# Two transformer layers on one core: the opening's weight splits, the norms' factors, the gathers' order and the table loads moved

### Which function is being tuned?

```python
def rms_norm(x, g):
    return x * rsqrt(mean(x * x, -1) + EPS) * g

# first layer
proj = rms_norm(x, ln1_g) @ w_in                   # opening: norm, then q, k, v
...                                                # window attention, gated delta rule
x = x + concat(attn, dn) @ w_out                   # output projection
h = rms_norm(x, ln2_g)
logits = h @ [router_group_w, router_expert_w]     # router, 8 + 64 columns
x = x + sum over 2 of 64 experts of gate * ((silu(h @ w_gate[e]) * (h @ w_up[e])) @ w_down[e])

# second layer
proj = rms_norm(x, norm_mix_g) @ w_in2
...                                                # mLSTM, short convolution, stick-breaking attention
x = x + merged @ w_out2                            # output projection
h2 = rms_norm(x, norm_mlp_g)
x = x + square(relu(h2 @ w_up2)) @ w_down2         # MLP, width 4096
out = rms_norm(x, norm_final_g)
```

### What was edited?

- Opening: unit 0 is split between the root and the evictions, unit 1 in the projection's stage. Four matmuls on `x`, whose result nobody reads, run as soon as its first part has landed.
- Table loads: `preload_act_table_set` places the load of ScalarE's table for the square root at given points.
- Norms behind the two output projections (`n2`, `h3`): `x` is transposed without the factor, its first half within the projection, ahead of the last unit (`turned_inside`), the second half behind it (`turned_rest`). The factor is formed later (`late_factor`): the router's logits are multiplied by it at their eviction, and the MLP's output by its square, as relu then square lets it through.
- Gathers: two of the four loads of `w_in2` that stood among the last stores of the experts are started once the third token tile is gathered. TensorE runs 22 matmuls whose result nobody reads in `combine`.
- Some buffers of the gated norm and the squares change their place.

```diff
+    def turned_inside(tag, gain, stat, sq):
+        s_t, s_h = local(f"{tag}_it"), local(f"{tag}_ih")
+        ready = Stream.left["dve"] + 2
+        def pe_also(pe, j):
+            if j == 3:
+                pe.wait_ge(evac["dve"], ready)
+                for c in range(KT // 2):
+                    for tt in range(TT):
+                        last = nc.tensor.transpose(PS[:, 4 + c, tt * P:(tt + 1) * P], x[:, tt, c * P:(c + 1) * P], ident)
+                    last.then_inc(s_t, 1)
         def act_also(act, st, j, left):
             if j == 2:
+                for c in range(KT // 2):
+                    act.wait_ge(s_t, c + 1)
+                    nc.scalar.activation(act_hi[:, c, :], PS[:, 4 + c, :], ACT.Copy, scale=col(gain, c)).then_inc(s_h, 1)
                 act.wait_ge(evac["dve"], left)
...
+        def dve_also(dve, st, j, left):
+            if j == 2:
+                for c in range(KT // 2):
+                    dve.wait_ge(s_h, c + 1)
+                    nc.vector.scalar_tensor_tensor(act_lo[:, c, :], PS[:, 4 + c, :], col(gain, c), act_hi[:, c, :].bitcast(F32), ALU.mult, ALU.subtract)
...
+    def turned_rest(tag, gain):
...
+        def pe_part(pe):
+            for c in range(H):
+                for tt in range(TT):
+                    last = nc.tensor.transpose(PS[:, c, tt * P:(tt + 1) * P], x[:, tt, (H + c) * P:(H + c + 1) * P], ident)
+                last.then_inc(s_t, 1)
...
+    def late_factor(tag, stat, sq):
...
+        def act_part(act, st):
+            act_squares(act, s_sq)
+            root_act(act)
+        def dve_part(dve, st):
+            dve_squares(dve, st)
+            dve.wait_ge(s_sq, 1)
+            st.then(nc.vector.tensor_tensor(stat[:, 0, 2:4], stat[:, 0, 2:4], stat[:, 1, 2:4], ALU.add))
+            root_dve(dve, st)
...
@@ turn_normalised, used by n1 and h2
             root_act(act)
+            if first_unit:
+                split_hi(act, 0, 0, 1)
...
                 V.tensor_scalar(by[:, tt, :], ident, stat[:, 2, tt:tt + 1], None, ALU.mult).then_inc(s_dg, 1)
+            if first_unit:
+                split_lo(dve, 0, 0)
...
+    def first_pe(pe):
+        pe.wait_ge(s_x[0], 16)
+        for _ in range(4):
+            nc.tensor.matmul(PS[:, 7, :], x[:, 0, 0:P], x[:, 0, 0:512], start=True, stop=True)
+    with together():
+        add_stage(sp=first_sp, pe=first_pe)
+        turn_normalised("n1", "ln1", stat_1, turn_1, first_act, first_dve, 2, True)
...
+    with together():
+        add_stage(act=lambda act, st: split_hi(act, 1, 1, 1), dve=second_split_dve)
+        dense("qkv", halves(w_in, 0, 6), "token", qkv_out, "act", pool_part=qkv_pool)
...
@@ normalise, for the heads of q, k and of the delta rule
+            if not loaded:
+                nc.scalar.preload_act_table_set("sqrt_and_others")
...
@@ experts, the last stores
-                for _ in range({0: 2, 2: 2}.get(e % 4, 0)):
+                for _ in range({0: 2}.get(e % 4, 0)):
...
@@ combine
             sp.drain().then_inc(s_go, 1)
+            sp.wait_ge(s_gather[2], 32)
+            for i in (2, 3):
+                load_unit(sp, ml_first + i, ml_first + i, ("p (c n) -> p c n", dict(c=KT)), slabs(w_in2, 0, RAW)[i].rearrange("(c p) n -> p c n", p=P))
...
+            nc.scalar.preload_act_table_set("sqrt_and_others")
...
+        def pe_part(pe):
+            for _ in range(22):
+                nc.tensor.matmul(PS[:, 7, :], ident, consts[:, 0:4, :].rearrange("p a b -> p (a b)"), start=True, stop=True)
...
@@ behind the second output projection
-    turn_normalised("h3", "mlp2", stat3, turn3, *last_squares(stat3, sq_h3))
+    turned_rest("h3", "mlp2")
...
@@ mlp
-                            nc.vector.tensor_tensor(x[:, t, f], x[:, t, f], PS[:, 4 * p + 2 * k:4 * p + 2 * k + 2, :], ALU.add).then_inc(s_add, 1)
+                            for i in (2 * k, 2 * k + 1):
+                                last = nc.vector.scalar_tensor_tensor(x[:, i, f], PS[:, 4 * p + i, :], factor2[:, i:i + 1], x[:, i, f], ALU.mult, ALU.add)
+                            last.then_inc(s_add, 1)
```

More of the change, by code:

```diff
@@ L428, in transposes, with normalise @@
         add_stage(pe=pe_part, act=act_part, dve=dve_part)
-    def normalise(tag, src, dst, ss, inv, width, scratch, eps_scale=None, extra=1.0):
+    def normalise(tag, src, dst, ss, inv, width, scratch, eps_scale=None, extra=1.0, loaded=False):
         groups = src.shape[1]
@@ L478, in square_of_x @@
         return nc.scalar.activation(sq[:, tt, s], x[:, tt, s], ACT.Square, accum_out=stat[:, half, tt:tt + 1])
-    def squares_between(stat, sq):
+    def turned_inside(tag, gain, stat, sq):
[8 more added lines that the diff above has]
+                    last.then_inc(s_t, 1)
         def act_also(act, st, j, left):
             if j == 2:
+                for c in range(KT // 2):
+                    act.wait_ge(s_t, c + 1)
+                    nc.scalar.activation(act_hi[:, c, :], PS[:, 4 + c, :], ACT.Copy, scale=col(gain, c)).then_inc(s_h, 1)
                 act.wait_ge(evac["dve"], left)
@@ L489, in act_also @@
                     square_of_x(stat, sq, tt, 1)
-        return act_also
+        def dve_also(dve, st, j, left):
[3 more added lines that the diff above has]
+                    nc.vector.scalar_tensor_tensor(act_lo[:, c, :], PS[:, 4 + c, :], col(gain, c), act_hi[:, c, :].bitcast(F32), ALU.mult, ALU.subtract)
+        return dict(pe_also=pe_also, act_also=act_also, dve_also=dve_also)
+    def turned_rest(tag, gain):
+        s_t, s_h = local(f"{tag}_rt"), local(f"{tag}_rh")
+        H = KT // 2
+        def pe_part(pe):
[4 more added lines that the diff above has]
+        def act_part(act, st):
+            for c in range(H):
+                act.wait_ge(s_t, c + 1)
+                nc.scalar.activation(act_hi[:, H + c, :], PS[:, c, :], ACT.Copy, scale=col(gain, H + c)).then_inc(s_h, 1)
+        def dve_part(dve, st):
+            for c in range(H):
+                dve.wait_ge(s_h, c + 1)
+                nc.vector.scalar_tensor_tensor(act_lo[:, H + c, :], PS[:, c, :], col(gain, H + c), act_hi[:, H + c, :].bitcast(F32), ALU.mult, ALU.subtract)
+        add_stage(pe=pe_part, act=act_part, dve=dve_part)
     def last_squares(stat, sq):
@@ L505, in dve_joins, with inverse_root @@
         st.then(nc.vector.tensor_tensor(stat[:, 0, 0:2], stat[:, 0, 0:2], stat[:, 1, 0:2], ALU.add))
-    def inverse_root(tag, stat):
+    def inverse_root(tag, stat, loaded=False):
         s_var, s_std = local(f"{tag}_var"), local(f"{tag}_std")
@@ L520, in inverse_root, with act_part, dve_part, turn_normalised @@
         return by_act, by_dve
-    def turn_normalised(tag, gain, stat, by, act_squares=None, dve_squares=None, n_act=0):
+    def late_factor(tag, stat, sq):
+        s_sq = local(f"{tag}_lsq")
+        act_squares, dve_squares, _ = last_squares(stat, sq)
+        root_act, root_dve = inverse_root(tag, stat)
+        def act_part(act, st):
+            act_squares(act, s_sq)
+            root_act(act)
+        def dve_part(dve, st):
+            dve_squares(dve, st)
+            dve.wait_ge(s_sq, 1)
+            st.then(nc.vector.tensor_tensor(stat[:, 0, 2:4], stat[:, 0, 2:4], stat[:, 1, 2:4], ALU.add))
+            root_dve(dve, st)
+        add_stage(act=act_part, dve=dve_part)
+    def turn_normalised(tag, gain, stat, by, act_squares=None, dve_squares=None, n_act=0, first_unit=False):
         s_sq, s_dg, s_t, s_h = (local(f"{tag}_{n}") for n in ("sq", "dg", "t", "h"))
-        root_act, root_dve = inverse_root(tag, stat)
+        root_act, root_dve = inverse_root(tag, stat, not act_squares)
         def act_part(act, st):
@@ L590, in first_dve, with second_split_dve @@
         st.wait()
[L592 to L598, removed]
+    def first_pe(pe):
[5 more added lines that the diff above has]
+        turn_normalised("n1", "ln1", stat_1, turn_1, first_act, first_dve, 2, True)
+    def second_split_dve(dve, st):
+        split_lo(dve, 1, 1)
         nc.vector.tensor_copy(token_u[:, :], cols[:, COLS["token"]:COLS["token"] + TT])
[L601 to L604, removed]
     q_tok = at("q_tok", o_b, [P, TT, 512])
@@ L636, in qkv_pool @@
         pool.dma_start(v_rows.rearrange("(t p) d -> p t d", p=P), v_tok[:, :, :]).then_inc(s_v[0], 16)
-    dense("qkv", halves(w_in, 0, 6), "token", qkv_out, "act", pool_part=qkv_pool)
+    with together():
+        add_stage(act=lambda act, st: split_hi(act, 1, 1, 1), dve=second_split_dve)
+        dense("qkv", halves(w_in, 0, 6), "token", qkv_out, "act", pool_part=qkv_pool)
     small_uses.append("ab")
@@ L648, in load_small, with small_product @@
         add_stage(pool=lambda pool, st: pool.dma_start(w_f32[:, :, :], w_dram).then_inc(s_small, 16))
-    def small_product(tag, w_f32, w_hi, w_lo, w_rows, n, dst, between=lambda: None):
+    def small_product(tag, w_f32, w_hi, w_lo, w_rows, n, dst, between=lambda: None, factor=None):
         landed = (small_uses.index(tag) + 1) * 16
@@ L665, in dve_later @@
             dve.wait_ge(s_p, 2)
```

(54 more changed lines are left out.)

### What does the profiler show before the change?

The page is one execution under the profiler, slowest core; times in us unless marked ns, Lnnn a source line. Parts: engine busy times, 40 slices in busy tenths (PEclk is TensorE's granted clock), DMA queues, the critical chain, the costliest instruction groups (busy, mean ns, idle before and its releaser), DMA issues.

```text
span 2682.7 us, 34161 instructions
## 1 busy us (share of the span) xinstructions
PE 2428.2 (91%) x13056; PEld 2066.1 (77%) x13056; DVE 1388.8 (52%) x1611; ACT 1136.3 (42%) x1393; POOL 348.2 (13%) x190
## 2 busy tenths in 40 slices
PE   6898599786899999998599789999999998899998
PEld 5667498766889999997488668888887667788886
DVE  2345567635799889998322442263222544333333
ACT  3344555332677777776223321212223751322222
POOL 0100011000445555552100000000000000000000
PEclk9899799997999999999799999999998999999999
DMA  5201000110799999998332023323330003223230
GB/s 206 94 17 47 1 1 1 59 72 0 275 362 375 377 377 380 379 382 316 111 112 79 1 92 97 94 94 95 94 106 5 1 31 127 71 94 96 94 102 37
DMA packets 145193, 359.01 MB, mean 134 GB/s; under 512 B 6620, under 2 KB 82524, under 8 KB 128448
## 3 DMA queue, kind: packets, MB, share of 16 engines
q1 hardware_dynamic: 142736, 346.64, 36.3%
q0 software_dynamic: 2352, 10.89, 1.1%
HBM read 337.57 MB, written 19.93 MB: 133 GB/s over the span
## 4 chain that ended last, share of the span: by engine, by line
PE 78%; DVE 8%; issue 5%; DMA 4%; ACT 3%; ACTq 1%; POOL 0%; DVEq 0%; POOLq 0%; SPq 0%
PE PS L332 22%; PE PS L1811 9%; PE PS L349 9%; PE PS L2636 6%; PE PS L2651 6%; PE PS L1797 5%; PE PS L1183 4%; DMA raw<-in_w_down 3%; DVE wlo L256 2%; PE PS L2433 2%; PE PS L2450 2%; PE PS L554 1%; PE PS L2474 1%; PE PS L1655 1%; ACT whi L249 1%
## 5 line engine op out<-in xcount | busy, mean ns | idle before, releaser
L256 DVE TENSOR_TENSOR wlo<-raw,whi 128x2048 fp32r<-128x2048 f32 x246 | 588.3, 2392 | 646.2 <-ACT whi L249 645.6
L249 ACT ACTIVATE whi<-raw 128x2048 fp32r<-128x2048 f32 x246 | 470.6, 1914 | 537.0 <-PE PS L332 171.6
L332 PE MATMUL PS<-act_hi,whi 128*128 128x512 f32 x688 | 268.2, 390 | 2.8 <-DVEq L2751 2.0
L332 PE MATMUL PS<-act_hi,wlo 128*128 128x512 f32 x688 | 267.7, 389 | 0.0
L332 PE MATMUL PS<-act_lo,whi 128*128 128x512 f32 x688 | 267.7, 389 | 0.0
L1775 POOL TENSOR_TENSOR st_lo<-sorted_h,st_hi 128x512 fp32r<-128x512 f32 x64 | 190.9, 2983 | 11.6 <-POOL st_hi L1772 11.6
L256 DVE TENSOR_TENSOR wlo_x<-raw,whi_x 128x2048 fp32r<-128x2048 f32 x64 | 147.2, 2299 | 24.6 <-ACT whi_x L249 24.3
L1811 PE MATMUL PS<-whi,st_hi 128*128 128x256 f32 x520 | 153.3, 295 | 6.9 <-POOL st_lo L1775 6.9
L332 PEld LDWEIGHTS PS<-act_hi,whi 128*128 128x128 f32 x688 | 129.1, 188 | 30.0 <-ACTq L2751 3.0
L332 PEld LDWEIGHTS PS<-act_hi,wlo 128*128 128x128 f32 x688 | 129.1, 188 | 26.9
L332 PEld LDWEIGHTS PS<-act_lo,whi 128*128 128x128 f32 x688 | 129.1, 188 | 26.9
(11 more groups left out here) (560 smaller groups left out, 5266.7 us busy)
## 6 DMA issues: line engine op xcount, KB each, us to landing
raw<-in_w_up SPq DMA_DIRECT2D x80, 1024.0 KB, 6.6
raw<-in_w_down SPq DMA_DIRECT2D x80, 1024.0 KB, 6.9
raw<-in_w_in SPq DMA_DIRECT2D x66, 1024.0 KB, 5.2
raw<-in_w_gate SPq DMA_DIRECT2D x64, 1024.0 KB, 7.2
y_sorted<-y_sb SPq DMA_DIRECT2D x64, 256.0 KB, 6.4
raw<-in_w_out SPq DMA_DIRECT2D x8, 1024.0 KB, 5.1
raw<-in_w_ml SPq DMA_DIRECT2D x4, 1024.0 KB, 5.3
raw<-in_w_sc SPq DMA_DIRECT2D x4, 1024.0 KB, 5.1
```

The costliest lines, as they stand in the source:

```text
L249: nc.scalar.activation(parts(u, wide)[0], raw[:, raw_slot(u), :], ACT.Copy).then_inc(hi_ready, 1)
L256: nc.vector.tensor_tensor(lo, raw[:, raw_slot(u), :], hi.bitcast(F32), ALU.subtract).then_inc(lo_ready, 1)
L332: last = nc.tensor.matmul(ps[:, m, :], a, b, start=(c == 0 and k == 0), stop=(c == KT - 1 and k == 2))
```

### What were the times without the change?

| what | value |
|---|---|
| median of 3 runs | 2686.05 us |
| lowest, highest | 2680.74, 2687.09 us |
| profiled execution, its own time | 2684.51 us |
| its span in the profile | 2682.7 us |
| mean granted TensorE clock | 0.955 of full speed |
| TensorE matmul busy | 2428.2 us, 91% |
| VectorE busy | 1388.8 us, 52% |
| ScalarE busy | 1136.3 us, 42% |
| GpSimd busy | 348.2 us, 13% |
| chain that ended last | PE 78%, DVE 8%, issue 5%, DMA 4%, ACT 3% |

### What happened to the run time?

Run time went down by 0.81%.

The changed kernel takes 2664.14 us (median of 4 runs, 2660.40 to 2666.80) against 2686.57 us for the kernel before: 22.4 us less. The ratio is 0.9919, with a 95% interval from 0.9904 to 0.9935. The profiled execution took 2660.4 us, its span is 2658.5 us, and its mean granted TensorE clock is 0.960 where it was 0.955.

A forecast was written before the change was run, and what follows sets the result against it. TensorE was taken to hold the chain outside the seams, so seam losses should leave the total almost whole. 8 + 8 + 5 + 5 - 1 = 25 us gave 2661; predicted 2660.5 us, range 2650 to 2671.

The forecast's parts named there:

- the seams: Stretches between long products, where TensorE is idle or on short dependent work; predicted to lose 8 + 8 + 5 + 5 us.
- extra costs: MLP's last eviction in two operations 0.3 us, table loads already there 1.3, hidden loads giving perhaps 1 back; net 1 in sum.
- Opening: Before the first projection: earlier weight splits let it start at about 24.9 instead of 30.43; with faster transposes, 8 us saved.
- The step that named the split as what the projection waits for: First projection matmul waits until 30.43 for both units' splits, begun at 23.80 behind the last eviction; could start about 24.9.
- The early matmuls: Four at the kernel's start may raise TensorE's clock before the 10.20 us transposing block, whose full-clock work takes about 7.
- Experts' end: Gathers behind the experts: 4 to 5 us less, earlier last store 1, table load 1.3, warm clock 2; counted as 8.
- Second output projection: From its end to the MLP, 19.0 us: squares, root and diagonals (3.5) go, half the 9.54 block moves inside; 5 saved.
- the transposes inside the projection: Half of the 9.54 us block moved into the second output projection, still paid for as plain transposes, perhaps 3.6 us a half.
- Router's norm: Same form as the norm behind the second output projection; router's weight split and product also get input earlier; 5 us saved.
- Explicit table loads: Requested where the table is already there: cost 1.3 us at query and key norms; small hidden loads give perhaps 1 back.
- The MLP's last eviction in two operations: At the MLP's end, splitting its last eviction into two operations was put at a cost of 0.3 us.
- The strongest way to a slower time: Deferred weight loads and 22 idle matmuls delay next layer's projection; other norms' table loads cost 1.3 each; ending near 2696.

### Why was the prediction right, and where it was not?

The prediction was that the seams lose 26 us and extra costs take back 1, for 2660.5 us in a range of 2650 to 2671. Measured were 2664.1 us and a gain of 22.4. The direction and the main mechanism were right. By the profiles the four seams lost 30.5 us, more than the 26 that were counted, and the costs were far larger than the 1. That the total still came out 3.6 us from the forecast is in part luck, as the two errors have opposite signs.

The main cause of the outcome is work taken out from between long products, where TensorE had waited for ScalarE and VectorE. Its largest part is the two norms behind the output projections: with these two alone put back as before, the kernel took 2679.8 us, 15.6 more than the changed one, and the two seams 14.3 more. Second is the opening: with both weight splits alone put back behind the evictions it took 2670.1, 6.0 more, and 5.7 of that stand in the opening itself. Third is the order of gathers and weight loads: with the two loads put back among the last stores it took 2673.3, 9.2 more, but of that only 3.3 are the later landing of the gather; the rest is, as far as the profiles tell, the clock, with 2.1 in the block behind the gathers and 2.9 in the MLP's first matmuls. Against these stand four table loads, which cost 5 to 6 us.

Point by point:

- *Opening, 8 us*, for weight splits that no longer wait behind the last eviction, and four early matmuls that warm the clock. It gave 9.35. The step that named the split as what the projection waits for was right: it started at 23.67 instead of 30.43 us. The rest was not in the sum. An idle stretch of 7.26 us ahead of the projection had let the clock fall to 1.2 GHz (0.50 in the windows view), and with 1.64 us it stayed at 2.4. The Trainium skill, "TensorE: Matmul & The Clock Gate", "The HAM clock gate", says that the clock falls when TensorE idles and rises with sustained work; at this place the traces agree, with 0.50 behind 7.26 us of idle time and 1.00 behind 1.64. The early matmuls were given more credit than they earned: the transposing block, put at about 7 us instead of 10.2, took 8.91, as the clock fell again ahead of it, and without them the opening took only 0.6 us more.
- *Experts' end, 8 us*, for gathers that share the memory path with less, a hidden table load and a warm clock. In this profile it gave 7.4: 4.3 from the store and the gathers, 1.3 from the table load, 1.8 from the block. The first two are as argued, but for one point: the gather that the adds wait for last is the sixth of eight, where the prediction took it for the last. The block's 1.8 was put down to the 22 idle matmuls and is not theirs: the same block took 9.0 to 10.3 us in four other profiles that have them, and 8.9 in one without. With it goes part of the gain: the seam took 44.1 us in the changed kernel, but 45.9, 48.8 and 48.8 in three other profiles that leave everything in it as it is there, against 51.5 before.
- *Second output projection, 5 us*, for squares, root and diagonals that go and a block of which half moves into the projection. It gave 7.5. The term that was mis-sized is the transposes inside the projection: put at about 3.6 us, they took 1.75, or 0.11 us each, at a granted clock of 1.00 (2.4 GHz). The 16 behind it, after 4.4 us of idle time, began at 0.50 and took 3.5.
- *Router's norm, 5 us*, for the same form. It gave 6.3. The router's product began 8.7 us sooner after the projection's end (11.8 instead of 20.5), of which 3.6 was paid for within the projection: 1.75 for the transposes, the rest for a start at the lower clock. The product itself took 6.95 us instead of 8.30. A new wait shows: the router's weights, whose load starts with the stage, now come last, at 595.4 us, half a microsecond behind the last eviction at 594.9.
- *Explicit table loads, a cost of 1.3 us at the query and key norms, with about 1 given back by hidden ones.* This is the step that failed. With the explicit loads in the head norms and the gated norm alone taken out, the kernel took 2658.2 us, 5.9 less. With them alone put into the kernel before, it took 2690.2 instead of 2684.9. Four such loads stand at the start of a stage, ahead of the squares that VectorE waits for. One was not needed, as the table was there. The other three had stood behind the squares, where VectorE's sums hid most of them. The prediction had named this, loads in other norms that each cost 1.3 on the path, but only as a part of its way to a slower time, and left it out of the sum. The Trainium skill, "ScalarE: Activation LUTs", "What ACT_TABLE_LOAD costs", gives 1283 ns for a load and 1380 ns for a drain; the traces show the 1.28 us, with the next operation 0.01 us behind it and no such drain.
- *The MLP's last eviction in two operations, a cost of 0.3 us.* From the MLP's first matmul to the end it is 360.13 instead of 360.02 us: at most this cost, and too small to tell from these profiles.
- *The strongest way to a slower time* had two parts. The table loads on the path came about. The projection held up by late weight loads and idle matmuls did not: the second layer's first projection ran as before (32.9 us for its first 144 matmuls in both).

The single reversals (15.6, 9.2 and 6.0 us more, and 5.9 less without the table loads) sum to 24.9 us, not 22.4; as the clock is granted at other places in each kernel, they need not add up.

What is left over are stretches that the change does not touch. The experts took 4.7 us less in the changed kernel's profile. But over the eight profiles of this study that stretch lies between 645.6 and 651.5 us in no order that follows any part of the change: 650.4 with the head table loads alone taken out, 645.6 with the idle matmuls alone taken out. The stick-breaking stretch, from the second layer's feature projections to the third branch's product, took 5.2 us more. There the granted clock fell once more in the changed kernel. In its windows view:

```profile
2052.00:2060.00 8.00, 7.13 (x40) 6.17 (x38) 0.00 (x0) 1.86 (x2) 0.00 (x0) 1.00 0.00 0
2060.00:2068.00 8.00, 7.54 (x21) 5.46 (x21) 0.00 (x0) 2.61 (x5) 0.00 (x0) 0.55 0.01 2
2068.00:2076.00 8.00, 8.00 (x24) 4.86 (x24) 4.53 (x7) 3.42 (x5) 0.00 (x0) 0.59 0.00 0
```

In the kernel before, at the same place:

```profile
2072.00:2080.00 8.00, 7.18 (x40) 6.21 (x38) 0.00 (x0) 1.81 (x2) 0.00 (x0) 1.00 0.00 0
2080.00:2088.00 8.00, 7.49 (x38) 5.37 (x39) 1.20 (x3) 4.90 (x8) 0.00 (x0) 1.00 0.01 2
2088.00:2096.00 8.00, 8.00 (x41) 5.61 (x40) 4.76 (x8) 5.49 (x9) 0.00 (x0) 1.00 0.00 0
```

TensorE does 79 matmuls in the last two windows before and 45 after, at nearly the same busy time. Why the clock falls there in one kernel and not in the other, with the same instructions, was not settled. It may still belong to the change: the two profiled kernels that leave the second layer as it was took 627.7 us for this stretch, and the six built from the changed kernel 630.4 to 632.9.

### What carries over to other kernels?

Look for the gain where a long product ends and the next begins: move the transposes into the product, where they ran at the full clock here (0.11 us each, and 0.22 behind the product), and let a norm's factor come late, by multiplying the product's output. Place a table load by hand only where its engine waits for something else anyway; at the start of a stage whose first result others wait for, it cost its full length of 1.28 us or more here, and where the table was already there it was pure loss. And shorten idle stretches of TensorE rather than fill them: here the shorter one kept the clock up by itself.

### What did the runs show of the hardware?

- The clock's falls move from kernel to kernel in code that is the same. The stretch from the second layer's feature projections to the third branch's product took 627.7 us in two of the eight profiles, 630.4 in three and 632.8 to 632.9 in three, and no other value. The Trainium skill, "TensorE: Matmul & The Clock Gate", "The HAM clock gate", says that the count of slow matmuls at a kernel's start differs from run to run of one kernel; what is seen here is late in the program and between kernels, and each was profiled once. Such steps of 2 to 5 us are as large as the parts of a change like this one, so a part is better read from its own seam than from the total.
- Matmuls that only keep TensorE busy raised the clock while they ran, but idle time behind them could undo it. Those in the gathers' stage began at 1259.6 us in the changed kernel, at a granted clock of 0.50, and ran at 1.00 from 1266 us on; in the kernel before, with TensorE idle, it stayed at 0.50 from 1275 to 1301 us. They ended near 1281.7, and the block behind them, at 1283.9, took 7.40 us. With the splits alone put back, TensorE idled for 3.8 us between the two instead of 2.2, and the block took 10.22 us; without any such matmuls it took 8.93.
- The length of the idle stretch alone does not tell how the next work runs. Behind idle stretches of 2.2, 3.6, 3.8, 3.9 and 6.7 us the block in that stage took 7.40, 9.02, 10.22, 10.30 and 9.50 us. In the opening, behind 1.5, 2.4, 2.5, 2.9 and 3.3 us, it took 7.41, 9.04, 8.91, 7.43 and 9.04.
- The granted clock that the profile shows is not all there is at the start of a program. With TensorE idle from the start, the kernel before ran only 5 to 8 transposes a microsecond from 13 to 19 us and 12 from 19 us on, while the view showed 1.00 for all of it.
